# Software DMA queue loads as well as adds two summed weight pieces, and one token sum is made a block later

**Trace summary.** The page is one execution under the profiler, slowest core; times in us unless marked ns, Lnnn a source line. Parts: engine busy times, 40 slices in busy tenths (PEclk is TensorE's granted clock), DMA queues, the critical chain, the costliest instruction groups (busy, mean ns, idle before and its releaser), DMA issues.

```text
span 1165.8 us, 17107 instructions
## 1 busy us (share of the span) xinstructions
PE 1077.7 (92%) x6522; PEld 864.3 (74%) x6522; DVE 841.2 (72%) x1754; ACT 385.6 (33%) x817; POOL 224.8 (19%) x225
## 2 busy tenths in 40 slices
PE   5999999999779998997888899999899999999997
PEld 3667798665467853444454479999899999999997
DVE  5197999688789999988671254488899999863221
ACT  2111233222110124433223223435456665642221
POOL 0011210000011223307577300001221222001112
PEclk9999999999999999995698889999899999999999
DMA  9220560022425425517669333124888888323331
GB/s 312 58 73 2 183 203 1 1 73 73 145 82 196 154 84 178 193 46 240 214 207 334 118 84 109 37 73 98 174 173 173 173 169 169 90 75 94 100 104 37
DMA packets 138764, 148.68 MB, mean 128 GB/s; under 512 B 9567, under 2 KB 105722, under 8 KB 137654
## 3 DMA queue, kind: packets, MB, share of 16 engines
q1 hardware_dynamic: 101077, 81.39, 23.2%
q0 software_dynamic: 32256, 54.86, 18.7%
q10 hardware_dynamic: 5349, 11.34, 2.7%
HBM read 142.05 MB, written 5.51 MB: 127 GB/s over the span
## 4 chain that ended last, share of the span: by engine, by line
PE 66%; DVE 21%; ACT 4%; issue 4%; POOL 3%; DMA 2%; ACTq 0%; DVEq 0%; SPq 0%
PE G L1162 7%; PE G L947 7%; PE G L1452 6%; PE G L1453 6%; PE G L1454 6%; PE G L927 5%; PE G L1543 4%; PE G L1544 4%; PE G L1545 4%; POOL vsel L3085 2%; ACT late L2648 2%; DVE hT L1738 2%; DVE odd_taps L1738 2%; DVE junk L1832 2%; PE TB L1543 2%
## 5 line engine op out<-in xcount | busy, mean ns | idle before, releaser
L1162 PE MATMUL G<-xnT,wring 128*128 128x280 f32 x512 | 136.0, 419 | 10.3 <-ACT nats L2587 5.0
L3085 POOL DMA_INDIRECT ksel<-in_cache_k_dram,gather_row x64 | 69.2, 1081 | 322.7 <-DVE gather_row L2000 176.3
L1162 PEld LDWEIGHTS G<-xnT,wring 128*128 128x128 f32 x512 | 97.7, 197 | 39.2 <-issue 6.7
L1452 PE MATMUL G<-hfH,whi 128*128 128x274 f32 x352 | 103.0, 293 | 2.8 <-DVE wlo L2135 1.4
L3128 POOL DMA_DIRECT2D piece<-in_w_up_dram x36 | 46.5, 1353 | 291.5 <-DMA piece<-in_w_up_dram 275.9
L1453 PE MATMUL G<-hfL,whi 128*128 128x274 f32 x352 | 102.1, 290 | 0.0
L1454 PE MATMUL G<-hfH,wlo 128*128 128x274 f32 x352 | 102.1, 290 | 0.0
L2926 ACT ACTIVATE pieceH<-piece 128x512 fp32r<-128x512 f32 x126 | 78.5, 628 | 63.8 <-PE G L1545 35.8
L2135 DVE TENSOR_TENSOR wlo<-wraw,whi 128x1408 fp32r<-128x1408 f32 (+1 forms) x20 | 35.2, 1758 | 77.3 <-ACT whi L2819 77.2
L2266 DVE TENSOR_TENSOR pieceL<-piece,pieceH 128x512 fp32r<-128x512 f32 x126 | 84.4, 685 | 2.4 <-ACT pieceH L2926 0.2
L1452 PEld LDWEIGHTS G<-hfH,whi 128*128 128x128 f32 x352 | 66.8, 190 | 3.3 <-DVE wlo L2135 1.6
(11 more groups left out here) (476 smaller groups left out, 2780.2 us busy)
## 6 DMA issues: line engine op xcount, KB each, us to landing
piece<-in_w_up_dram SPq DMA_DIRECT2D x90, 256.0 KB, 3.2
wring<-in_w_in_dram SPq DMA_DIRECT2D x8, 2048.0 KB, 7.5
wraw<-in_w_down_dram SPq DMA_DIRECT2D x16, 704.0 KB, 4.7
piece<-in_w_up_dram POOLq DMA_DIRECT2D x36, 256.0 KB, 5.0
qB<-scr_q SPq DMA_DIRECT2D x32, 256.0 KB, 3.8
wring<-in_w_in_dram ACTq DMA_DIRECT2D x3, 2048.0 KB, 10.0
wring<-in_w_o_dram SPq DMA_DIRECT2D x2, 2048.0 KB, 12.9
wraw<-in_w_up_dram SPq DMA_DIRECT2D x8, 512.0 KB, 5.6
```

The costliest lines, as they stand in the source:

```text
L1162: last = pe.matmul(out[:, i, 0:b - a], w[:, j, c:c + P], x[:, j, a:b], start=(j == 0), stop=(j == depth - 1))
L1452: pe.matmul(out, w_hi, x_hi, start=start, stop=False)
L3085: pool.indirect_dma_start(dst[:, c, :], None, cache, bass.IndirectOffsetOnAxis(ap=gather_row[:, i // 4, (i % 4) * 2 + c:(i % 4) * 2 + c + ...
```

**Old kernel.**

- median of 3 runs: 1166.89 us (1166.5 to 1167.6)
- profiled execution: its time, its span: 1167.6 us, 1165.8 us
- PE, DVE, ACT, POOL busy: 92%, 72%, 33%, 19%
- mean granted TensorE clock: 0.957
- queue q1 (hardware), q0 (software), share of 16 DMA engines: 23.2%, 18.7%

**Task.**

```python
xn2 = rms_norm(x, g_ffn)
up = xn2 @ w_up                                   # 548 tokens, 1024 -> 2 x 2816
a_up, b_up = up[..., :D_FF], up[..., D_FF:]
a_ext = jnp.concatenate([ffn_past.astype(a_up.dtype), a_up], axis=1)
a_c = causal_dwconv(a_ext, fcw, fcb)
x = x + (jax.nn.silu(a_c) * b_up) @ w_down
```

**Modification.** SyncE's queue now loads only A11, A12 and A22. GpSimd issues both parts of S1 and S3: the load, a wait until it has landed, and the accumulating add; it also takes over the waits for free buffers. Which two slices of `w_up` make a sum, and their order, stay as they were. Sum `p = 3` of the token side moves from the block f = 2 to f = 3, and with it its place in TOKEN_ORDER. In the last step the low parts of hidden blocks 0 to 2 are made before `take_c22` instead of behind it.

```diff
--- before.py
+++ after.py
@@ -567,7 +567,7 @@
 
 
     WO_PARTS = 4
-    TOKEN_SUMS = {0: (), 1: (0,), 2: (1, 2, 3), 3: ()}
+    TOKEN_SUMS = {0: (), 1: (0,), 2: (1, 2), 3: (3,)}
     BY_ACT = ("ya", "v", "qs", "ks")
 
     AT_TOKENS, AT_BUCKETS = {11: (0, 1), 19: (2,), 21: (3,)}, {12: (0, 1), 20: (2,), 22: (3,)}
@@ -701,10 +701,8 @@
             return s_row_then_piece[2 + m % 2], 16 + 32 * (m // 2) + 16 * parts
         if j == A22:
             return s_query_then_piece[m % 2], 16 * len(range(m % 2, NS, 3)) + 16 * (m // 2) + 16 * parts
-        i, turns = (m % 3, m // 3) if j == S1 else (3 + m % 2, m // 2)
-        if parts == 1:
-            return (s_x[0], s_x[1], s_x[4], s_qi[0], s_qi[1])[i], (48, 16, 16, 16, 16)[i] + 16 * (turns + 1)
-        return s_value_then_piece[i], 32 * VALUE_HOMES.count(i) + 16 * (turns + 1)
+        at = m % 3 if j == S1 else 3 + m % 2
+        return s_value_then_piece[at], 32 * VALUE_HOMES.count(at) + 32 * (m // 3 if j == S1 else m // 2) + 16 * parts
 
     SUMS, TOOK = COMPARE + 1, 2 * len(COUNTED_STEPS)
     TAKEN = ("u2", "c11", "u3", "c22", "c21", "c12", "a_full")
@@ -713,7 +711,7 @@
 
         return S["compare_or_take"], 2 * len(COUNTED_STEPS) + len(TAKEN) * m + TAKEN.index(what) + 1
 
-    TOKEN_ORDER = [("plain", 0), ("high", 0), ("plain", 1), ("plain", 2), ("plain", 3), ("high", 1), ("high", 2), ("high", 3), ("high", 4)]
+    TOKEN_ORDER = [("plain", 0), ("high", 0), ("plain", 1), ("plain", 2), ("high", 1), ("high", 2), ("plain", 3), ("high", 3), ("high", 4)]
 
     def tokens_at(what, p):
 
@@ -846,29 +844,19 @@
                 src = up_piece(f, 0, 0)
             elif j == A12:
                 src = up_piece(f, 0, 1)
-            elif j == S3:
-                src = up_piece(f, 1, 0)
             else:
                 src = up_piece(f, 1, 1)
             sp.dma_start(piece(pieceR, m, j)[:, :, :], src).then_inc(arrived(m, j, 1)[0], 16)
 
         def up_pieces():
 
-            ready(sp, ("ub", FS - 3))
-            for j in (S1, A11, A12, S3, A22):
-                load_piece(0, j)
-            ready(sp, ("ub", FS - 2))
-            load_piece(1, S1)
-            ready(sp, ("ub", FS - 1))
-            for j in (A11, A12, S3, A22):
-                load_piece(1, j)
-            load_piece(2, S1)
-            for m in range(STEPS - 2):
-                for j in (A11, A12, S3, S1, A22):
-                    n = m + 3 if j == S1 else m + 2
-                    if n < STEPS:
-                        sp.wait_ge(S["value_or_piece_used"], product_of(m, j))
-                        load_piece(n, j)
+            for m in range(STEPS):
+                if m < 2:
+                    ready(sp, ("ub", FS - 3 + 2 * m))
+                for j in (A11, A12, A22):
+                    if m >= 2:
+                        sp.wait_ge(S["value_or_piece_used"], product_of(m - 2, j))
+                    load_piece(m, j)
 
         for i, (k, n, parts) in enumerate(fblocks):
             if i < 3:
@@ -2365,12 +2353,15 @@
                 low_piece(m + 1, A12)
             if m:
                 gate_pieces(m - 1)
+            if not more:
+                for f in range(3):
+                    low_hidden(f)
             take_c22(m)
             if more:
                 low_piece(m + 1, S3)
                 low_piece(m + 1, S1)
             else:
-                for f in range(5):
+                for f in range(3, 5):
                     low_hidden(f)
             take_c21(m)
             if more:
@@ -3122,16 +3113,27 @@
             values(i)
 
 
-        def add_piece(m, j):
-
-            pool.wait_ge(*arrived(m, j, 1))
-            pool.dma_start(piece(pieceR, m, j)[:, :, :], up_piece(FS + m, int(j == S1), 0), accum_op=ALU.add).then_inc(arrived(m, j, 2)[0], 16)
-
-        add_piece(0, S1)
-        add_piece(0, S3)
-        for m in range(1, STEPS):
-            add_piece(m, S1)
-            add_piece(m, S3)
+        def summed_piece(m, j, first, second):
+
+            out, done = piece(pieceR, m, j)[:, :, :], arrived(m, j, 1)
+            pool.dma_start(out, up_piece(FS + m, *first)).then_inc(done[0], 16)
+            pool.wait_ge(*done)
+            pool.dma_start(out, up_piece(FS + m, *second), accum_op=ALU.add).then_inc(done[0], 16)
+
+        ready(pool, ("ub", FS - 3))
+        summed_piece(0, S1, (1, 1), (1, 0))
+        summed_piece(0, S3, (1, 0), (0, 0))
+        ready(pool, ("ub", FS - 2))
+        summed_piece(1, S1, (1, 1), (1, 0))
+        ready(pool, ("ub", FS - 1))
+        summed_piece(1, S3, (1, 0), (0, 0))
+        summed_piece(2, S1, (1, 1), (1, 0))
+        for m in range(STEPS - 2):
+            pool.wait_ge(S["value_or_piece_used"], product_of(m, S3))
+            summed_piece(m + 2, S3, (1, 0), (0, 0))
+            if m + 3 < STEPS:
+                pool.wait_ge(S["value_or_piece_used"], product_of(m, S1))
+                summed_piece(m + 3, S1, (1, 1), (1, 0))
 
         y_s = OUT["y_sample"].rearrange("b s d -> (b s) d")
         head = P - NS - META_F
```

**Effect.** The kernel now needs 3.0% more time.

The changed kernel took 1200.18 us (median of 4, 1197.54 to 1201.47) beside 1166.7 us for the kernel before, a ratio of 1.0295 (95% interval 1.0256 to 1.0336). Timed again later it was 1204.36 beside 1165.45 us, 1.0342 (1.0307 to 1.0377). The profiled execution after has a span of 1196.4 us against 1165.8 us.

The account below looks back on a forecast made before the run. The prediction took GpSimd's chain, 12.2 us per step against TensorE's 10.6 us, to bound the changed kernel. Its terms, 24 - 3 + 2 - 0.8 + 0.5, about 23 us, gave 1189 us, range 1171 to 1207 us.

Parts of the forecast that it names:

- this chain: In the steps, GpSimd's own issue, landing and add take 12.2 us per step, 1.6 us over TensorE's 10.6; slower 0.87.
- one piece on GpSimd: In the steps, 4.7 + 1.3 + 0.1 = 6.1 us per piece; over 15 steps the excess costs 24 us.
- Prefetch: From the sum for step 2 to that for step 17, pieces loaded ahead give perhaps 3 us back.
- The moved token sum: Around the first step, it removes a wait of about 0.8 us but puts some 3.5 us of VectorE work ahead.
- a wait of 0.8 us ahead of the last plain block: Ahead of the last plain block, the late token sum takes this wait out, about 0.8 us saved.
- 2 us in the first step: Of some 3.5 us of VectorE work put ahead of the first low parts, 2 us counted as lost.
- low parts moved in the last step: In the last step, the moved low parts are worth 0 to 1 us, entered as + 0.5 in the sum.
- The other side: In the steps, a GpSimd load landing within 3.9 us behind an add gives about 1165 us; faster 0.07, same 0.06.

**Why the prediction was right about the cause and too low on its size.**

- **The main cause, shown.** A step here is one of the 18 blocks of 128 columns that TensorE multiplies in the up projection. Each needs two weight pieces, S1 and S3, that are made by a load and an accumulating add into the same tile; the landing of a transfer is the time from its issue until it has arrived. The kernel is slower because GpSimd now passes two landings in a row in every step: load, wait, add for one piece, and only then the same for the next. That takes 2 x 6.57 = 13.1 us, more than the 10.7 us in which TensorE does a step. VectorE waits for the finished S1 of the next step and TensorE for VectorE, so that TensorE follows at 13.16 us, in 14 steps 34.3 us more than before. With the loads moved and nothing else the kernel took 1204.95 us beside 1163.02 us. With the same loads in the same queue, but both issued before the first wait, it took 1164.72 us. So the order of issues and waits is what costs, and not the queue or its bytes by themselves. The prediction named this chain and forecast slower, as it came out.

- **The term that was mis-sized: one piece on GpSimd.** The prediction took 4.7 us for the landing of a load behind an add, 1.3 us for the issue of the add and 0.1 us, 6.1 us in all. Measured, the piece takes 6.57 us: a landing of 5.5 us (median), 0.77 us from the start of the add's issue to that of the next load, not 1.3, and about 0.3 us between a landing and the add. The landing was taken 0.8 us too short, the issue 0.5 us too long, and the gap between them 0.2 us too short. (Counted as the prediction did, from the end of the add's issue, 1.28 us after its start, the landing is 5.0 us, 0.3 us more than it took.) A step was forecast at 12.2 us against 10.6 us and is 13.16 us against 10.71 us, 2.45 us more instead of 1.6. (The two pairs of adds from which the prediction read 10.6 us lie 11.15 us apart; 10.71 us is the mean of 14 steps.) Over 15 steps that makes 36.8 us where 24 us were put down, 12.8 us too little. This is the whole of the miss: 22 us was forecast in total (its terms add up to 22.7), and 33.5 us were measured. On a second occasion it was 38.9 us; a step took 13.49 us in the trace of that time, 2.78 us more than before, and 14 such steps make 38.9 us.

- **Why a load lands late there.** In the middle of the steps, with the load of S3 alone in GpSimd's queue, or both loads issued next to each other, a load of 256 KB lands 3.5 us after its issue (3.3 to 3.7). The last add had then been issued about 5 us earlier or more, and some of these adds had not landed yet: one issued at 881.15 us landed 6.3 us later, and the load issued at 886.52 us, still ahead of that, took 3.4 us. Issued 0.8 us behind the start of an add, a load lands after 5.5 us. So about 2 us of the landing come with the add just ahead. Of these 0.5 us are the load's own issue, which shows 1.28 us there instead of 0.77; what share of the rest is the queue's order and what the add's transfer was not measured apart. Something else counts as well, which was not followed up: ahead of the steps, two loads of the changed kernel with no add in the 4.7 us before them took 4.5 and 4.7 us (issued at 784.67 and 809.04 us). Landings of 3.5 us in a row would give 2 x (3.5 + 0.3 + 0.8) = 9.2 us per step, or 10.2 us with the longer issue, an estimate under TensorE's 10.7 us. By this estimate two landings in a row do not suffice for the loss: it takes the late landing too, which comes from the same order of issues. No run changed one of the two without the other.

- **Prefetch, nearly as forecast.** The prediction took 3 us off for pieces loaded ahead. One of the 15 steps, that from step 1 to step 2, still took 10.8 us, and the next 14 waited: 2.45 us given back. S3 has two buffers and S1 three, but the add that finishes S1 of step 3 was issued at 833.89 us and landed 4.7 us later, 0.2 us after VectorE had begun to wait for it, so that there was no greater stock.

- **The moved token sum.** The prediction took out a wait of 0.8 us ahead of the last plain block and put in 2 us in the first step, and 0.5 us for the low parts moved in the last step, 1.7 us together. The first wait did go; the first low part became a new wait of 4.0 us, the older wait for A11 of step 1 fell from 3.3 to 1.3 us, and the lower clock ended sooner (the granted clock from 824 to 834 us was 1.00 instead of 0.84). Moved alone, with the low parts of the last step, it came to 1164.51 us beside 1163.02 us, 0.2% (0.05 to 0.36). That this is near 1.7 us says little for the terms. In the traced executions the stretch from the last residual adds ahead of the up projection (that of the last-but-one column block) to the sum by which VectorE takes the first result of step 1 took 72.7 us before and 72.5 us with the token sum moved, and the stretch from the same sum in the last step to the end 161.2 and 161.3 us: neither the 2 us nor the 0.5 us showed. The kernel with both loads issued first, which leaves the token sum where it was, shows the same 0.2%.

- **The other side.** The prediction's way to an equal time was a load that lands within 3.9 us even behind an add. Loads do land within 3.9 us, but not behind an add: from 845 us on, the fastest there took 4.8 us.

The Trainium skill, page "DMA: Bandwidth & Descriptors", section "Anatomy of one DMA — SWDGE (gpsimd) path", says that DMA engines do not wait on semaphores, and that the wait happens on the issuing sequencer ahead of the dispatch. The traces agree: in the middle of the steps of the changed kernel GpSimd is idle 4.5 us ahead of an add (117.6 us in 26 waits), and the load of the next piece, which did not depend on that add, is issued only behind it. The same section fits a fixed 2.0 us and bytes at 436 GB/s, an estimate of 2.6 us for 256 KB; the runs here measured a median of 3.5 us in the middle of the steps and 5.5 us right behind an add, and the measurement decides.

**What to carry to other kernels.**

Before a load is moved to the queue that also waits for it, add up that engine's chain for one period, landings included, and compare it with the period of the engine that sets the pace; idle issue time says nothing about it (GpSimd is busy only 21% of the span in the slower kernel). If a queue has to do load and dependent add for several pieces, issue all the loads ahead of the first wait: with one landing per step instead of two in a row, the loss fell from 3.6% to 0.2%. Take the landing time in the state in which the transfer will run, since a load issued right behind an accumulating DMA landed 2 us later than one issued about 5 us behind it.

**What the runs showed of the hardware that was not expected.**

- GpSimd's issue of a load takes 0.77 us when the one before is over, and shows 1.28 us when it begins 0.77 us into an add's issue of 1.28 us. Both are over 2.05 us after the add began, which is what the two take by themselves: the overlap that the timeline shows gains nothing.
- An add lands in 4.6 us (median) after its issue in the changed kernel. With only the load of S3 moved, the add of S1 was issued right behind that of S3; it showed 1.81 us of issue and landed 6.8 us after the start of its own issue (medians).
- TensorE's waits in the steps of the changed kernel, one in each of 14 steps and none over 3.1 us, hardly lowered the granted clock: it was 0.98 from 845 to 1000 us. In the second trace of that kernel, with waits of up to 4.5 us, it was 0.96, and with only the queue changed, with waits of up to 4.2 us, 0.94.
